# Four-layer diffusion transformer on eight cores: squares of the norms added in pairs, one bias table for both sides, layer 0's modulation in slots of its own, stages placed anew

**Trace summary.** One profiled execution on the slowest core, in us unless ns is written; L12 is line 12 of the kernel. 1 busy time (PEld: TensorE's weight loads), 2 busy tenths in 40 slices (PEclk: granted clock), 3 DMA queues, 4 the chain that ended last, 5 costly groups with the idle time before them and its releaser, 6 DMA issues.

```text
span 2401.6 us, 37510 instructions; the slowest of 8 cores (2380.6 to 2401.6 us)
## 1 busy us (share of the span) xinstructions
PE 2296.9 (96%) x13146; PEld 1100.2 (46%) x13146; DVE 1133.4 (47%) x1731; ACT 1164.6 (48%) x1882; POOL 388.4 (16%) x671
## 2 busy tenths in 40 slices
PE   3898989999999999999999999999999999999999
PEld 1543334455444544354444544444554455444444
DVE  2455444554456433444544445564444663335443
ACT  3664653533356478743234446563352656754111
POOL 3112111311103310011000210131210141000000
PEclk9999999999999999999999999999999999999999
DMA  9878888995535764599573687689755155453444
GB/s 206 134 129 147 159 151 145 137 177 101 97 57 86 119 106 71 97 157 173 93 146 69 102 145 134 122 142 170 124 98 85 27 91 90 71 114 53 74 77 114
DMA packets 93766, 275.53 MB, mean 115 GB/s; under 512 B 18704, under 2 KB 28304, under 8 KB 93584
## 3 DMA queue, kind: packets, MB, share of 16 engines
q0 software_dynamic: 76544, 245.17, 61.9%
q1 hardware_dynamic: 17040, 27.96, 3.7%
HBM read 500.27 MB, written 11.67 MB: 213 GB/s over the span
## 4 chain that ended last, share of the span: by engine, by line
PE 85%; DMA 8%; ACT 3%; issue 2%; DVE 2%; POOL 1%; ACTq 0%; DVEq 0%; SPq 0%; POOLq 0%
PE psall L729 84%; DMA arena<-rpbx 4%; DMA WC<-ada_w 1%; DMA arena<-ada_w 1%; ACT arena L753 1%; ACT RS L753 1%; DMA WC<-mlp_w 1%; PE psall L737 1%; DVE arena L775 0%; DVE NT L775 0%; DVE arena L764 0%; ACT SQ L753 0%; POOL RT L764 0%; POOL hT L798 0%; DVE yT L775 0%
## 5 line engine op out<-in xcount | busy, mean ns | idle before, releaser
L729 PE MATMUL psall<-arena 128*128 128x512 bf16 (+10 forms) x3960 | 797.7, 349 | 21.3 <-ACT arena L753 7.3
L753 ACT ACTIVATE arena<-psall 128x512 bf16<-128x512 f32 (+6 forms) x662 | 406.2, 626 | 683.5 <-PE psall L729 667.4
L729 PE MATMUL psall<-hT,WC 128*128 128x512 bf16 x2608 | 607.1, 382 | 18.1 <-DVE hT L909 4.9
L775 DVE SCALAR_TENSOR_TENSOR yT<-psall,mod,yT 128x512 f32<-128x512 f32 x480 | 359.5, 750 | 489.3 <-PE psall L729 488.3
L729 PEld LDWEIGHTS psall<-arena 128*128 128x128 bf16 (+2 forms) x3960 | 346.9, 97 | 438.6 <-issue 83.3
L729 PE MATMUL psall<-hT,arena 128*128 128x512 bf16 x2072 | 470.9, 380 | 2.9 <-DVE arena L775 2.4
L775 DVE SCALAR_TENSOR_TENSOR arena<-psall,arena 128x512 bf16<-128x512 f32 x384 | 264.4, 690 | 415.3 <-ACT arena L753 410.2
L729 PEld LDWEIGHTS psall<-hT,WC 128*128 128x128 bf16 x2608 | 250.3, 98 | 318.6 <-issue 43.2
L729 PE MATMUL psall<-arena,WC 128*128 128x512 bf16 x1408 | 327.2, 380 | 6.5 <-DVE yT L775 2.3
L729 PEld LDWEIGHTS psall<-hT,arena 128*128 128x128 bf16 x2072 | 200.3, 98 | 233.9 <-issue 7.0
L729 PEld LDWEIGHTS psall<-arena,WC 128*128 128x128 bf16 x1408 | 134.2, 98 | 167.4 <-issue 16.5
(11 more groups left out here) (90 smaller groups left out, 1101.8 us busy)
## 6 DMA issues: line engine op xcount, KB each, us to landing
WC<-mlp_w POOLq DMA_DIRECT2D x128, 512.0 KB, 6.5
arena<-mlp_w POOLq DMA_DIRECT2D x128, 512.0 KB, 6.2
WC<-ada_w POOLq DMA_DIRECT2D x88, 512.0 KB, 9.0
WC<-even_w_in POOLq DMA_DIRECT2D x36, 512.0 KB, 8.8
arena<-rpbx SPq DMA_DIRECT2D x64, 240.0 KB, 5.9
WC<-even_w_out POOLq DMA_DIRECT2D x16, 512.0 KB, 7.0
WC<-odd_w_in POOLq DMA_DIRECT2D x16, 512.0 KB, 7.5
WC<-odd_w_out POOLq DMA_DIRECT2D x16, 512.0 KB, 6.1
```

The lines of the kernel that those rows point to most:

```text
L729: h.matmul(R(out), lhsT=R(lhsT), rhs=R(rhs), start=start, stop=stop, skip_group_check=skip))
L753: return lambda h: h.activation(out=R(out), in_=R(in_), func=func, **kw)
L775: P.add("dve", [lambda h: h.scalar_tensor_tensor(out=R(out), in0=R(in0), scalar=scalar, in1=R(in1), op0=op0, op1=op1)], reads, writes, vdu ...
```

**Starting point.**

| | us |
|---|---|
| median of 3 runs | 2399.43 |
| range of the runs | 2396.6 to 2400.96 |
| the profiled execution | 2403.16 |
| span of its slowest core (core 5) | 2401.6 |
| spans of the eight cores | 2380.6 to 2401.6 |
| PE busy in that span | 2296.9 |
| PE idle (span less busy) | 104.7 |

**Reference program.**

```python
def rms_norm(x, g):
    y = x * rsqrt(mean(x * x, axis=-1) + EPS)
    return y * g

def ada_mod(s, w, b):                    # six vectors of 1024
    return split((s @ w + b)[:, None, :], 6, axis=-1)

def na_latent(q, k, v, k_ctx, v_ctx, rpb):
    ...                                  # 8 x 16 neighbourhood on a 16 x 64 grid
    s_loc = s_loc + bias                 # bias = rpb[:, dr, dc]
    s_loc = where(valid, s_loc, NEG_INF)
    p = softmax(concatenate([s_loc, s_ctx]))
    ...

for l in range(4):
    hp, hs = modulate(yp, norm1_g[l], ...), modulate(ys, norm1_g[l], ...)
    ...                                  # even: conv || attention; odd: pooling || latent attention
    yp = yp + g1p * mix_p;  ys = ys + g1s * mix_s
    yp = yp + g2p * sq_relu_mlp(modulate(yp, norm2_g[l], sh2p, sc2p), w1[l], w2[l])
    ys = ys + g2s * sq_relu_mlp(modulate(ys, norm2_g[l], sh2s, sc2s), w1[l], w2[l])
```

**Change tried.**

`norm` squares two blocks, adds them on VectorE or GpSimd (the scheduler chooses), and gives TensorE the sum: four matmuls with `ones` instead of eight. The table `rpbx` holds 16 pieces instead of 32 in a layer: one side is loaded and exponentiated, copied for the other side, and each side's rows that do not count are set to zero by memsets of 32 partitions each. The modulation's part B is split in B (12 tiles) and C (4 tiles), and layer 0's part B comes through a ring of five slots in the arena, words 4096 to 9216. In layer 0 the tiles of `v` come after those of `q` and `k`. The model's DMA rate and latency, its duration for pairs of matmuls, and the spans and banks in `CF` and `ZN` are new numbers.

```diff
-    DMA_RATE = 0.29e6
+    DMA_RATE = 0.28e6
...
-                fin = dma_free + 0.8
+                fin = dma_free + 1.5
...
-CF = dict(t0=1.9, cP0=33.6, cS0=82.0, hPa=-0.7, hPb=77.4, aBa=4.1, aBb=108.5, hS0=69.4, aS=(6.0, 13.2, 0.3, 0),
...
+CF = dict(t0=-15.3, cP0=2.2, cS0=129.5, hPa=30.0, hPb=46.3, aBa=-14.1, aBb=60.5, aCa=100.4, aC=0.9, hS0=80.5,
...
-            tiles = range(0, 8) if part == "A" else range(8, 24)
+            tiles = {"A": range(0, 8), "B": range(8, 20), "C": range(20, 24)}[part]
...
-            for kc in range(8):
-                sq = Tl(P, SQ)
-                ACT(sq[:], yT[:, kc, blk(tb)], AF.Square, [by[tb][kc]], [sq.b], key=key)
-                MMG([(pt[:], ones[:], sq[:], kc == 0, kc == 7)], [sq.b, bconst], [pt.b], key=key)
+            for c in range(4):
+                sq = [Tl(P, SQ), Tl(P, SQ)]
+                for a in range(2):
+                    ACT(sq[a][:], yT[:, 2 * c + a, blk(tb)], AF.Square, [by[tb][2 * c + a]], [sq[a].b], key=key)
+                f = lambda h, sq=sq: h.tensor_tensor(out=R(sq[0][:]), in0=R(sq[0][:]), in1=R(sq[1][:]), op=ALU.add)
+                P.add(("dve", "pool"), {"dve": [f], "pool": [f]}, [sq[0].b, sq[1].b], [sq[0].b],
+                      {"dve": vdur(512, "dve", True), "pool": 0.75}, key=key)
+                MMG([(pt[:], ones[:], sq[0][:], c == 0, c == 3)], [sq[0].b, bconst], [pt.b], key=key)
...
-                for u in range(8):
-                    a, sd, b = u // 4, u // 2 % 2, u % 2
+                for u in range(4):
+                    a, b = u // 2, u % 2
                     sg = Tl(P, stg)
-                    DMA("sp", [(sg[:], rpbx[i, (2 * j + a) * 4 + u % 4])], [], [sg.b], None, key=hk - 3.0 + u * 0.01)
-                    ACT(tt_[:, a * 2 + sd, b * 480:b * 480 + 480], sg[:], AF.Exp, [sg.b], [tt_.b], key=hk - 1.9 + u * 0.05)
+                    DMA("sp", [(sg[:], rpbx[i, 4 * j + u])], [], [sg.b], None, key=hk - 3.0 + u * 0.01)
+                    ACT(tt_[:, a * 2, b * 480:b * 480 + 480], sg[:], AF.Exp, [sg.b], [tt_.b], key=hk - 1.9 + u * 0.05)
+                sides = tt_[:, :, :].rearrange("p (a s) x -> p s a x", s=2)
+                f = lambda h, sides=sides: h.tensor_copy(out=R(sides[:, 1]), in_=R(sides[:, 0]))
+                P.add(("dve", "pool"), {"dve": [f], "pool": [f]}, [tt_.b], [tt_.b],
+                      {"dve": 0.155 + 1.92 * 0.3, "pool": 0.17 + 1.92 * 0.9}, key=hk - 1.6)
+                for r in range(4):
+                    part = slice(32 * r, 32 * r + 32)
+                    sv = tt_[part, :, :].rearrange("p (a s) (b x) -> p s a b x", s=2, b=2)
+                    if r < 3:
+                        MEMSET(sv[:, 0, :, :, (9 + r) * 40:480], 0.0, [tt_.b], key=hk - 1.5)
+                    MEMSET(sv[:, 1, :, :, 0:(r + 1) * 40], 0.0, [tt_.b], key=hk - 1.5)
...
-        group("adaB0", ada_part, 0, "B")
+        group("adaB0", lambda: ada_part(0, "B", Arena(4096, SZ).ring(5, (128, 8, 256), BF16, "WA2")))
+        group("adaC0", ada_part, 0, "C")
```

More of the change, by code:

```diff
@@ L529, in _rpb_expand @@
     p = np.arange(128)
[L530 to L535, removed]
+    a = (p // 32)[:, None, None, None]
+    bl = np.arange(2)[None, :, None, None]
+    kc = (p % 32)[:, None, None, None] + 32 * bl
+    e = 4 - np.arange(12)[None, None, :, None]
+    q = np.arange(40)[None, None, None, :] + 24 * bl
     dr = a + e
     qcs = np.clip(q - 8, 0, 48)
-    ok = (kc >= qcs) & (kc < qcs + 16) & np.where(side == 0, dr >= -4, dr <= 3)
-    shape = (128, 2, 2, 12, 40)
-    dri = np.broadcast_to(np.clip(dr + 7, 0, 14), shape)
+    ok = (kc >= qcs) & (kc < qcs + 16)
+    shape = (128, 2, 12, 40)
+    dri = np.broadcast_to(dr + 7, shape)
     dci = np.broadcast_to(np.clip(kc - q + 15, 0, 30), shape)
     out = np.where(np.broadcast_to(ok, shape), rpb[:, :, dri, dci], np.float32(-1e4))
-    out = out.reshape(2, 8, 128, 4, 480).transpose(0, 1, 3, 2, 4)
-    return np.ascontiguousarray(out.reshape(2, 32, 128, 480)).astype(np.float32)
+    out = out.reshape(2, 8, 128, 2, 480).transpose(0, 1, 3, 2, 4)
+    return np.ascontiguousarray(out.reshape(2, 16, 128, 480)).astype(np.float32)
 class Group:
@@ L558 @@
 CPN = sum(n for _, n in CPK)
-CF = dict(t0=1.9, cP0=33.6, cS0=82.0, hPa=-0.7, hPb=77.4, aBa=4.1, aBb=108.5, hS0=69.4, aS=(6.0, 13.2, 0.3, 0),
[L562 to L565, removed]
+CF = dict(t0=-15.3, cP0=2.2, cS0=129.5, hPa=30.0, hPb=46.3, aBa=-14.1, aBb=60.5, aCa=100.4, aC=0.9, hS0=80.5,
+          aS=(0, 0, 0, 12.3), mPa=(-4.0, 15.1, 0, 17.2), mPb=(1.135, 0.9, 0.897, 1.064), aA=0.596,
+          mS=(0.1, -12.7, -4.6, -1.0), aPa=(0, -20.9, 0, -5.3), aPb=(0.942, 0.772, 0.877, 0.389), aB=0.385)
+ZN = dict(conv=(0, 1, 2, 3, 4, 5, 6, 7), mP=((4, 5, 6, 7), (0, 1, 2, 3, 4, 5, 6, 7), (5, 6, 7), (5, 6, 7)),
+          mS=((0, 1, 2, 3, 4, 5, 6, 7), (0, 1, 2, 3, 4, 5, 6, 7), (5, 6, 7), (3, 4, 5, 6, 7)), pool=(3, 4, 5, 6, 7),
           out=(3, 4, 5, 6, 7), u=(3, 4, 5, 6, 7), ada=(6, 7))
@@ L587, in build @@
     owout = din("odd_w_out", (2, 4, 128, 2048))
-    rpbx = din("rpbx", (2, 32, 128, 480))
+    rpbx = din("rpbx", (2, 16, 128, 480))
     PAd = din("PA", (128, 2560))
@@ L695, in build @@
         bmodB = P.bufs(4, "modB")
+        bmodC = P.bufs(4, "modC")
         ALLZ = list(range(8))
@@ L718, in isb, with MMG @@
             return True
-        def MMG(items, reads, writes, key=None, par=1):
+        def MMG(items, reads, writes, key=None, par=False):
             dur = 0.0
@@ L729, in MMG @@
                            h.matmul(R(out), lhsT=R(lhsT), rhs=R(rhs), start=start, stop=stop, skip_group_check=skip))
-            return P.add("pe", fns, reads, writes, dur / par, key=key)
+            return P.add("pe", fns, reads, writes, dur / 2 + 0.106 if par else dur, key=key)
         def MMK(out, pairs, reads, writes, key=None):
@@ L851, in ada_part @@
             loads = []
-            tiles = range(0, 8) if part == "A" else range(8, 24)
-            n0 = 0 if part == "A" else 16
+            tiles = {"A": range(0, 8), "B": range(8, 20), "C": range(20, 24)}[part]
+            n0 = 2 * tiles[0]
             pt = bank(ZN["ada"])
@@ L872, in ada_part @@
                         [bmodA[l], bsm], [bmodA[l]])
-            else:
-                pv = pt[:, 0:64].rearrange("p (n m) -> p n m", m=2)
+            elif part == "B":
+                pv = pt[:, 0:48].rearrange("p (n m) -> p n m", m=2)
                 for m in range(2):
-                    TT(mod[:, l, 16:48, m], pv[:, :, m], adab_sb[:, l, 16:48], ALU.add, [pt.b, bsm], [bmodB[l]])
+                    TT(mod[:, l, 16:40, m], pv[:, :, m], adab_sb[:, l, 16:40], ALU.add, [pt.b, bsm], [bmodB[l]])
                 for m in range(2):
@@ L879, in ada_part @@
                         [bmodB[l], bsm], [bmodB[l]])
+            else:
+                pv = pt[:, 0:16].rearrange("p (n m) -> p n m", m=2)
+                for m in range(2):
+                    TT(mod[:, l, 40:48, m], pv[:, :, m], adab_sb[:, l, 40:48], ALU.add, [pt.b, bsm], [bmodC[l]])
             return loads
@@ L962, in tile_ @@
                     STT(yT[:, n, blk(tb)], pt[:], mod[:, l, 40 + n, m:m + 1], yT[:, n, blk(tb)],
-                        ALU.mult, ALU.add, [pt.b, bmodB[l], by[tb][n]], [by[tb][n]])
+                        ALU.mult, ALU.add, [pt.b, bmodC[l], by[tb][n]], [by[tb][n]])
                 if qd == 3:
@@ L1390, in even_attn @@
             wq = [wt(2 + n, 0.1 + n * 0.02) for n in range(2)]
-            wv = [wt(n, 0.11 + n * 0.02) for n in range(2)]
+            wv = [wt(n, (1.19 if joint else 0.11) + n * 0.02) for n in range(2)]
+            wk = [wt(4 + n, 1.15 + n * 0.02) for n in range(2)]
             for k in range(nb):
@@ L1395, in even_attn @@
                     qk_tile(0, k, j, wq[j // 2])
-                    v_tile(k * 4 + j, wv)
-            wk = [wt(4 + n, 1.15 + n * 0.02) for n in range(2)]
+                    if not joint:
+                        v_tile(k * 4 + j, wv)
             for k in range(nb):
@@ L1401, in even_attn @@
                     qk_tile(1, k, j, wk[j // 2])
+            if joint:
+                P.key = 3
+                for vt in range(4 * nb):
+                    v_tile(vt, wv)
             def conv(j, key):
@@ L1446, in even_attn @@
                               qTm[hv[a], j, s * 256:(s + 1) * 256], True, True) for c in range(2) for a in range(2)],
-                            [bk[0][j], bq[0][j]], [s_.b], par=2)
+                            [bk[0][j], bq[0][j]], [s_.b], par=True)
                         p_ = Tl(P, Pr)
@@ L1485, in even_attn @@
                             MMG([(s_[:, a * 512:(a + 1) * 512], kcT[hv[a], j, rg * 128:(rg + 1) * 128], qTm[hv[a], j, hf * 512:(hf + 1) * 512],
-                                  True, True) for a in range(2)], [bkc, bq[hf][j]], [s_.b], par=2)
+                                  True, True) for a in range(2)], [bkc, bq[hf][j]], [s_.b], par=True)
                             ACT(p_[:], s_[:], AF.Exp, [s_.b], [p_.b])
@@ L1495, in even_attn @@
```

(5 more changed lines are left out.)

**Effect.** The kernel now needs 0.65% less time.

The changed kernel takes 2381.7 us (median of five runs) where the kernel before, on the same chip, takes 2396.6: a ratio of 0.9935, with a 95% interval of 0.9919 to 0.9951. It is about 15.6 us faster, less than half of the 36 us that were forecast, and outside the range. One of the five runs of the changed kernel, at 2789.8 us, was disturbed on four cores and is left out of the ratio.

What follows compares the result with a forecast made beforehand. The prediction took TensorE, busy 2296.9 of 2401.6 us, to bound the kernel. Its terms for the norms' matmuls, the bias table and the start gave 2399 - 22 - 10 - 4 = 2363 us, with a range of 2335 to 2392.

Steps and rivals of the forecast that it cites:

- the 96 additions: In the norms, on VectorE and GpSimd: they lengthen each chain a little, mattering only where TensorE has nothing else ready; unpriced.
- The matmuls' term: In the norms' sums of squares: pairing removes 96 matmuls of 0.233 us each, about 22 us of TensorE's time.
- The bias table's term: In layer 0's attention, 180 to 360 us: half the table's loads and exponentials go, shortening TensorE's waits; 10 us.
- The start's term: In the first 60 us: the modulation's own slots only reorder the same bytes; the new order gains 4 us.
- The forecast's way to a slower kernel: Sample side's values wait for twelve modulation tiles; with new order, 45 us idle, about 2408 us; slower by over 0.2%: 0.07.

**Why the prediction was right in direction and wrong in size.**

The forecast was 2363 us, 36 less than before: 22 from the 96 matmuls that pairing removes, 10 from halving the bias table's loads, 4 from the new order at the start. Measured are 15.6, 20 short. Below, "by the ratios" compares whole times, each as a ratio to the kernel before on the same chip; "by the traces" compares when TensorE's last matmul ended, on the mean of six cores of one execution.

**The main cause of the shortfall is GpSimd's share of the additions.** The forecast had said that the 96 additions fall on VectorE and GpSimd, busy 47% and 16%, and lengthen each norm's chain a little, which matters only where nothing else is ready for TensorE, and its sum put them at nothing. That is the step that failed: they cost 10 to 14 us. With the order of instructions kept and only the 42 additions on GpSimd cut from 512 columns to 8, the kernel was 13.9 us faster by the ratios (0.9877, the changed kernel's is 0.9935), 12.1 by the traces and 9.6 by the plain times (2372.1 us against 2381.7); cutting the 54 on VectorE as well brought nothing more (0.9879). A busy share of 16% is a mean over 2400 us. The additions stand in the norms, at the few places where TensorE's next work depends on one chain: on the four cores whose matmul records are complete in both traces, 4.2 of the 10.9 us lost are lost within 30 us, at one group of norms behind layer 2's attention. There GpSimd takes 1.31 us for an addition where the model that fixed the order has 0.75, and it slows VectorE, which makes the products of the neighbouring norm at that moment. How much is due to each of the two was not separated.

**The matmuls' term was right in TensorE's time, but only some two thirds of it came off the end.** TensorE's time in the norms' sums fell by 21.5 us, 22 had been worked out. With the 96 matmuls issued again in the same order, the kernel was only 14.4 us slower by the ratios and 16.1 by the traces, because its idle time shrank by 5.4 us: TensorE is the bound, but not at every place. So pairing brought 14 us and cost 14. With the time of unpaired norms in the changed kernel's order the ratio was 0.9948, which leaves 3 us by the ratios and 7 by the traces and by the plain times, for pairing all in all.

**The bias table's term was too large, and most of it did not come where it was forecast.** 10 us had been given to layer 0's attention. With half of the table's bytes taken out of the kernel before, and its order kept, the kernel was 6.2 us faster by the ratios and 7.2 by the traces, of which only 2.6 fell between 180 and 360 us. ScalarE's waits for the table (core 1) fell from 59.3 us to 7.4 with the whole change, but only to 45.4 with the bytes alone. In the changed kernel layer 0's attention, measured between the same amounts of TensorE's work, takes 112.5 us instead of 121.3; between the same amounts of work the bytes alone gave only 1.9 of these 8.8. The rest is the placement's, the halved exponentials' or that of other work in the new order, and was not isolated.

**The start's term had the wrong sign.** 4 us were given to the new order; instead TensorE had done the same work at 185.3 us and not at 179.7. (The work is counted in columns of matmuls, the norms' sums left out, and the point is 107 us of them at 2400 columns to the us.) Its idle time to there grew from 45.9 to 53.5 us, and its matmuls other than the norms' sums took 126.7 us instead of 123.4 for the same work, while the sums took about 5 us less. The clock bears on the second: on core 1 the granted clock, 1.00 from 75 to 105 us before, was 0.69 from 85 to 95 us after, a stretch partly at the lower of the chip's two levels, 1.2 and 2.4 GHz, in which TensorE was busy 5.79 us of 10. The forecast's way to a slower kernel, values that wait behind the modulation's tiles, was near it: the values had been moved to the end for that reason, and were missing as filler. But putting them back among the query tiles, with the modulation's slots moved, filled that hole and opened another, and the kernel reached the same point at 189.1 us. With all 96 additions made small it came there only 1.0 us earlier than the changed kernel, so they are at most a small part of it. The cause stays open.

**The account.** Of the 15.6 us, about 3 (the traces say 7) are pairing's, 6.2 are the halved loads' as measured in the order of before, and some 6 are left for the rest of the new order, the start's loss taken off, as the difference of the measured parts and not as a run of their own. The 20 us that are missing from the forecast's 36 are more than made up by four terms: up to 14 for the additions, 8 for the matmuls, 4 for the loads, and 10 between a start 4 us early and one 5.6 us late. They come to some 35, so the new order behind the start, for which nothing had been forecast, gave about 15 back. That the gain came out in the right direction is, by these sums, owed in good part to this, and no run isolated it.

**What to carry to other kernels.**

When work moves from the bounding engine to an idle one, price the receiving instruction where it will stand: its own duration on that engine, and what runs beside it at that moment, not the engine's mean share. An addition that is free on one engine (54 of them here) can cost about 0.3 us apiece on another (10 to 14 us for 42). To price one step of a change in a kernel whose order a program makes, keep the order and make the step's instruction small or issue it twice; undoing it, as when layer 0's value tiles were put back here, lets the whole order move.

**What the runs showed of the hardware.**

GpSimd and VectorE slow each other when both read two tensors from the on-chip memory, SBUF. In the changed kernel's core 1, the 39 products `NT` (VectorE's product of a block with its norm: two inputs in SBUF, besides a scalar) that overlap an addition on GpSimd take 1.18 us, the 145 others 0.76; the 22 additions that overlap such a product take 1.45 us, the 20 others 1.15. The 16 products `yT`, whose one input is in PSUM, that overlap an addition take 0.74 us, as the others do with 0.75.

The 1.18 us is a mean of two kinds: of the 39, 15 take 0.74 to 0.76 us as if alone, and 17 take 1.64 to 1.74, with seven between. All 15 began before the addition, by 0.1 us or more; the 17 began after it or less than 0.05 us before. And an addition that begins within a product takes up to 1.66 us. So here the one that begins second waits for the first. With GpSimd's additions small, the row of the products `NT` (core 1) is back at 767 ns, from 851 in the changed kernel and 761 in the kernel before:

```profile
L775 DVE SCALAR_TENSOR_TENSOR NT<-yT,A,RS 128x512 f32<-128x512 f32 x184 | 134.5, 767 | 26.4 <-ACT RS L753 17.5 <-POOL hT L798 7.5 <-ACT hT L753 0.7
```

The Trainium skill, page "SBUF — State Buffer", section "Who interferes with whom", says that a VectorE instruction with two inputs in SBUF contends with a GpSimd instruction that reads SBUF. The trace agrees, with 1.18 us beside 0.76.

The same addition of 512 bf16 columns takes 0.43 us on VectorE (54 of them) and 1.31 us on GpSimd (42); alone, without a product beside it, still 1.15. The rows of the changed kernel, core 1:

```profile
L904 DVE TENSOR_TENSOR SQ<-SQ 128x512 bf16<-128x512 bf16 x54 | 23.4, 433 | 49.1 <-ACT SQ L753 34.9 <-ACT sTb L753 14.1
L904 POOL TENSOR_TENSOR SQ<-SQ 128x512 bf16<-128x512 bf16 x42 | 54.9, 1308 | 54.9 <-ACT SQ L753 36.3 <-DVE arena L764 14.3 <-POOL hT L798 3.1
```
